# Sums of squares for three RMS norms: first chunks added on VectorE, handed to TensorE as two bf16 halves

### What does this kernel compute?

```python
def rms_norm(x, g):
    xf = x.astype(jnp.float32)
    y = xf * lax.rsqrt(jnp.mean(xf * xf, axis=-1, keepdims=True) + EPS)
    return (y * g.astype(jnp.float32)).astype(x.dtype)

for l in range(DEPTH):
    h = rms_norm(x, mix_norm[l])          # l = 1: the third norm that the change touches
    proj = h @ w_in[l]                    # q, k, v, u/v of the gating unit, branch gates
    ...                                   # attention branch, spatial gating branch
    merged = gates[..., :D_MODEL] * branch_a + gates[..., D_MODEL:] * branch_b
    x = x + merged @ w_out[l]
    h2 = rms_norm(x, ffn_norm[l])         # l = 0 and l = 1: the other two
    x = x + (jax.nn.silu(h2 @ w_gate[l]) * (h2 @ w_up[l])) @ w_down[l]
```

### What does the change do?

For each of the three norms and each tile, the first `summed[t]` chunks are no longer taken by TensorE one by one: 9, 10 and 11 chunks for the three tiles of layer 0's feed-forward norm, 5, 6 and 7 for layer 1's mixer norm, 8 and 9 for the two tiles of layer 1's feed-forward norm. ScalarE writes chunk 0's squares in 32 bits to a buffer for the sum (a temporary that is free at the time, or columns of a region of activations). VectorE adds each further chunk's bf16 squares to it, one group later, behind that group's residual add. After the last of them it rounds the sum to bf16 (the high half), subtracts that from the sum for the low half, and TensorE takes both halves with two matmuls against the ones, placed two groups after the last add. The chunks from `summed[t]` on go as before.

```diff
-def plan_norm(outs, lag, per_out, per_next, need):
+def plan_norm(outs, lag, per_out, per_next, need, summed):
     for i, (o, t) in enumerate(outs):
-        N.stat.setdefault(i + lag, []).append((o, t))
+        if o < summed[t]:
+            if o:
+                N.adds.setdefault(i + 1, []).append((o, t))
+            if o == summed[t] - 1:
+                N.stat.setdefault(i + 3, []).append((o, t))
+        else:
+            N.stat.setdefault(i + lag, []).append((o, t))
...
-        self.ffn_norm = plan_norm(self.outs, 1, 3, 4, need)
+        self.ffn_norm = plan_norm(self.outs, 1, 3, 4, need, ({0: 9, 1: 10, 2: 11}, {0: 8, 1: 9})[l])
...
-            self.next_norm = plan_norm(self.downs[NPART - 1], 2, 2, 16, {t: n + 1 + t for t in range(3)})
+            self.next_norm = plan_norm(self.downs[NPART - 1], 2, 2, 16, {t: n + 1 + t for t in range(3)},
+                                       {0: 5, 1: 6, 2: 7})
...
+    sum_hi, sum_lo = svt[:, 0:256].bitcast(BF16), svt[:, 256:512].bitcast(BF16)
...
+    def sum_of(N, t, n):
+        if N[1] == "ffn":
+            return tm[t][:, 0:n].rearrange("p (a n) -> p a n", a=2)
+        return chunks(1)[:, 2 * t:2 * t + 2, 768:1152].bitcast(F32)
...
-        def stat(N, t, o, n, count):
+        def stat(N, t, o, n, count, summed=0):
             name = (*N, t, "st")
-            if o == 0:
+            if o == max(summed - 1, 0):
                 bank_free(name)
+            if summed and o == summed - 1:
+                e.wait_ge(*C["halves", (*N, t)])
+                e.matmul(out=pv(name)[:, 0:n], lhsT=ones_bf[:], rhs=sum_hi[:, 0:n], start=True, stop=False)
+                e.matmul(out=pv(name)[:, 0:n], lhsT=ones_bf[:], rhs=sum_lo[:, 0:n], start=False, stop=False).then_inc(
+                    *C.up("pe_done", ("halvesfree", (*N, t)), ("ps", name)))
+                return
             e.wait_ge(*C["sq", (*N, t, o)])
...
+        def first_square(N, t, src, n):
+            e.activation(out=sum_of(N, t, n), in_=src.rearrange("p (a n) -> p a n", a=2), func=AF.Square).then_inc(
+                *C.up("act_done", ("sq", (*N, t, 0))))
...
                     e.wait_ge(*C["tmfree", P.tm.before[name]])
+                    if p == 0 and i < 3 and P.tm.slot[name] < L.nt:
+                        e.wait_ge(*C["halves", (l, "ffn", P.tm.slot[name])])
...
+            def add_squares(N, nm, i, halves):
+                for (o, t) in N.adds.get(i, []):
+                    n = L.tt[t][1]
+                    acc = sum_of(nm, t, n)
+                    e.wait_ge(*C["sq", (*nm, t, o)])
+                    e.wait_ge(*C.own("dve_done"))
+                    e.tensor_tensor(out=acc, in0=acc, in1=sqb[P.sq.slot[(*nm, t, o)]][:, 0:n].rearrange("p (a n) -> p a n", a=2), op=ALU.add).then_inc(
+                        *C.up("dve_done", ("sqfree", (*nm, t, o))))
+                    if o == N.summed[t] - 1:
+                        hi, lo = (v[:, 0:n].rearrange("p (a n) -> p a n", a=2) for v in (sum_hi, sum_lo))
+                        if halves:
+                            e.wait_ge(*C["halvesfree", halves[-1]])
+                        halves.append((*nm, t))
+                        e.wait_ge(*C.own("dve_done"))
+                        e.tensor_copy(out=hi, in_=acc).then_inc(*C.up("dve_done"))
+                        e.wait_ge(*C.own("dve_done"))
+                        e.tensor_tensor(out=lo, in0=acc, in1=hi, op=ALU.subtract).then_inc(*C.up("dve_done", ("halves", (*nm, t))))
...
                 e.tensor_tensor(out=xchunks(L.x_regions, o)[:, off:off + n], in0=pv(name)[:, 0:n], in1=xold(L, o)[:, off - base:off - base + n],
                                 op=ALU.add).then_inc(*C.up("dve_done", ("bank", name), ("xsum", k(-1, o, t)), ("xofree", k(o))))
+                add_squares(L.ffn_norm, (l, "ffn"), i, halves)
                 ffn_h(i)
```

More of the change, by code:

```diff
@@ L97 @@
     stt: dict = field(default_factory=dict)
-def plan_norm(outs, lag, per_out, per_next, need):
-    N = Norm()
+    summed: dict = field(default_factory=dict)
+    adds: dict = field(default_factory=dict)
+def plan_norm(outs, lag, per_out, per_next, need, summed):
+    N = Norm(summed=summed)
     end = {}
     for i, (o, t) in enumerate(outs):
-        N.stat.setdefault(i + lag, []).append((o, t))
+        if o < summed[t]:
[5 more added lines that the diff above has]
+            N.stat.setdefault(i + lag, []).append((o, t))
         end[t] = i
@@ L225, in __init__ @@
         self.bank, self.bank_before, self.held = {}, {}, {}
+        self.sum_home = {}
         self.proj = Ring([0, 1])
@@ L386, in walk @@
             self.op(L, ("out", o, t), self.group)
-            self.sq.take((l, "ffn", t, o))
+            if o:
+                self.sq.take((l, "ffn", t, o))
+            else:
+                self.sum_home[(l, "ffn", t)] = self.tm.held[t]
             for (so, st) in L.ffn_norm.stat.get(i, []):
@@ L398, in walk @@
                 if l == 0 and p == NPART - 1:
-                    self.sq.take((1, "mix", t, o))
+                    if o:
+                        self.sq.take((1, "mix", t, o))
                     for (so, st) in L.next_norm.stat.get(i, []):
@@ L705, in tensor_program @@
                     for (o, t) in P.layers[0].next_norm.stat.get(P.layers[0].next_norm_n + i, []):
-                        stat((1, "mix"), t, o, 384, NCH)
+                        stat((1, "mix"), t, o, 384, NCH, P.layers[0].next_norm.summed[t])
                 kv_group(L, 1)
@@ L788, in tensor_program @@
                 for (so, st) in L.ffn_norm.stat.get(i, []):
-                    stat((l, "ffn"), st, so, L.tt[st][1], NCH)
+                    stat((l, "ffn"), st, so, L.tt[st][1], NCH, L.ffn_norm.summed[st])
             n_outs = len(L.outs)
@@ L812, in tensor_program @@
                         for (so, st) in L.next_norm.stat.get(i, []):
-                            stat((1, "mix"), st, so, 384, NCH)
+                            stat((1, "mix"), st, so, 384, NCH, L.next_norm.summed[st])
     def scalar_program(e):
@@ L1029, in scalar_program @@
                 e.wait_ge(*C["xsum", k(-1, o, t)])
-                square((l, "ffn"), t, o, xchunks(L.x_regions, o)[:, off:off + n], n)
+                if o:
+                    square((l, "ffn"), t, o, xchunks(L.x_regions, o)[:, off:off + n], n)
+                else:
+                    e.wait_ge(*C["tmfree", P.sum_home[(l, "ffn", t)]])
+                    first_square((l, "ffn"), t, xchunks(L.x_regions, o)[:, off:off + n], n)
                 ffn_rstd(i)
@@ L1047, in scalar_program @@
                         e.wait_ge(*C["xsum", k(p, o, t)])
-                        square((1, "mix"), t, o, xchunks(L.x_regions, o)[:, off:off + n], n)
+                        if o:
+                            square((1, "mix"), t, o, xchunks(L.x_regions, o)[:, off:off + n], n)
+                        else:
+                            first_square((1, "mix"), t, xchunks(L.x_regions, o)[:, off:off + n], n)
                         for st in L.next_norm.rstd.get(i, []):
@@ L1276, in vector_program @@
                 gated(L, br, o, t)
+            def add_squares(N, nm, i, halves):
[15 more added lines that the diff above has]
+                        e.tensor_tensor(out=lo, in0=acc, in1=hi, op=ALU.subtract).then_inc(*C.up("dve_done", ("halves", (*nm, t))))
+            halves = []
             def ffn_h(i):
@@ L1318, in vector_program @@
                     if last and l == 0:
+                        add_squares(L.next_norm, (1, "mix"), i, halves)
                         for (st, c) in L.next_norm.stt.get(i, []):
```

### What did one profiled run look like?

One profiled execution on the slowest core, in us unless ns is written; L12 is line 12 of the kernel. 1 busy time (PEld: TensorE's weight loads), 2 busy tenths in 40 slices (PEclk: granted clock), 3 DMA queues, 4 the chain that ended last, 5 costly groups with the idle time before them and its releaser, 6 DMA issues.

```text
span 3488.9 us, 48466 instructions; the slowest of 8 cores (3479.3 to 3488.9 us)
## 1 busy us (share of the span) xinstructions
PE 3444.0 (99%) x18898; PEld 1807.9 (52%) x18898; DVE 996.5 (29%) x2039; ACT 616.1 (18%) x1078; POOL 134.1 (4%) x251
## 2 busy tenths in 40 slices
PE   7999999999999999999999999999999999999999
PEld 3455556666666666666665444444444444444444
DVE  5653432224122122121126733422230211202102
ACT  4662111112000000000013742111120000000000
POOL 0000000000000000000000000000000000000000
PEclk9999999999999999999999999999999999999999
DMA  8422453363334234334345233454534533534434
GB/s 205 83 49 40 71 106 67 70 134 64 70 70 85 55 61 85 62 62 77 62 113 123 61 61 73 85 110 82 129 60 80 90 73 63 88 71 79 80 72 122
DMA packets 50045, 287.42 MB, mean 82 GB/s; under 512 B 5536, under 2 KB 6048, under 8 KB 26656
## 3 DMA queue, kind: packets, MB, share of 16 engines
q0 software_dynamic: 35280, 235.03, 37.4%
q1 hardware_dynamic: 14544, 49.29, 4.3%
HBM read 501.48 MB, written 17.83 MB: 149 GB/s over the span
## 4 chain that ended last, share of the span: by engine, by line
PE 97%; ACT 1%; DMA 1%; DVE 1%; issue 1%; SPq 0%; DVEq 0%; ACTq 0%; POOLq 0%
PE ps L590 91%; PE ps L629 2%; PE ps L598 1%; PE ps L662 1%; PE ps L744 1%; DMA sb_R<-xt 0%; PE ps L749 0%; DMA sb_wsl<-wts 0%; PE ps L721 0%; DVE sb_R L1055 0%; PE ps L776 0%; PE ps L755 0%; ACT sb_R L907 0%; ACT L907 0%; ACT L875 0%
## 5 line engine op out<-in xcount | busy, mean ns | idle before, releaser
L590 PE MATMUL ps<-sb_R,sb_wsl 128*128 128x384 bf16 (+1 forms) x12800 | 2378.4, 347 | 0.7 <-DVE sb_CR L1228 0.5
L590 PEld LDWEIGHTS ps<-sb_R,sb_wsl 128*128 128x128 bf16 x12800 | 1250.1, 98 | 1094.8 <-issue 2.0
L590 PE MATMUL ps<-sb_CR,sb_wsl 128*128 128x384 bf16 (+1 forms) x3520 | 655.7, 347 | 0.0
L590 PEld LDWEIGHTS ps<-sb_CR,sb_wsl 128*128 128x128 bf16 x3520 | 344.4, 98 | 302.6
L1302 DVE TENSOR_TENSOR sb_CR<-ps,sb_tm 128x384 bf16<-128x384 f32 (+1 forms) x220 | 134.4, 611 | 1131.0 <-PE ps L590 1131.0
L1039 ACT ACTIVATE sb_tm<-ps 128x384 f32<-128x384 f32 (+1 forms) x220 | 117.4, 533 | 1637.6 <-PE ps L590 1632.5
L1316 DVE TENSOR_TENSOR sb_R<-ps,sb_R 128x384 f32<-128x384 f32 (+1 forms) x320 | 195.5, 611 | 442.5 <-PE ps L590 393.8
L590 PE MATMUL ps<-sb_wsl,sb_R 128*128 128x512 bf16 x1088 | 255.7, 384 | 4.1 <-DMA sb_wsl<-wts 3.2
L1335 POOL DMA_DIRECT2D sb_wsl<-wts x244 | 128.8, 528 | 3294.3 <-PE ps L590 2492.7
L855 ACT ACTIVATE sb_tm<-ps 128x384 f32<-128x384 f32 (+1 forms) x160 | 85.3, 533 | 604.0 <-PE ps L590 596.7
L590 PEld LDWEIGHTS ps<-sb_wsl,sb_R 128*128 128x128 bf16 x1088 | 106.2, 99 | 127.8 <-issue 11.7
(11 more groups left out here) (84 smaller groups left out, 867.8 us busy)
## 6 DMA issues: line engine op xcount, KB each, us to landing
sb_wsl<-wts POOLq DMA_DIRECT2D x180, 1024.0 KB, 9.4
sb_wsl<-wts POOLq DMA_DIRECT2D x64, 704.0 KB, 6.7
sb_R<-xt SPq DMA_DIRECT2D x12, 768.0 KB, 13.4
sb_CR<-x SPq DMA_DIRECT2D x16, 576.0 KB, 9.1
xs<-sb_R SPq DMA_DIRECT2D x16, 576.0 KB, 9.7
sb_CR<-xs SPq DMA_DIRECT2D x16, 512.0 KB, 8.5
out<-sb_R SPq DMA_DIRECT2D x32, 256.0 KB, 2.3
sb_R<-xt SPq DMA_DIRECT2D x1, 1024.0 KB, 22.7
```

Source lines behind the costliest of these rows:

```text
L590: mm = e.matmul(out=pv(full)[:, 0:n], lhsT=lt, rhs=rh, start=(i == 0), stop=(i == len(pairs) - 1))
```

### How fast was the old version?

| | |
|---|---|
| median of 3 runs | 3489.87 us (fastest 3489.84) |
| profiled execution, its own time | 3490.48 us |
| span of its slowest core | 3488.9 us (cores: 3479.3 to 3488.9) |
| mean granted TensorE clock of the cores | 0.997 to 0.999 |
| TensorE busy | 3444.0 us, 99% of the span, 18898 matmuls |
| VectorE busy | 996.5 us, 29%, 2039 instructions |
| ScalarE busy | 616.1 us, 18%, 1078 instructions |
| chain that ended last | TensorE 97% |

### What did the forecast say?

TensorE was taken to bound the kernel where the change acts; 36 matmuls at 0.162 us (5.8 us) and 13 at 0.216 us (2.8 us) gave 8.6 us less, so 3481.2 us, between 3479 and 3485 us.

### What happened to the run time?

| | before | after |
|---|---|---|
| median | 3490.48 us | 3482.91 us |
| profiled execution, its own time | 3490.48 us | 3482.85 us |
| span of the slowest core | 3488.9 us | 3481.3 us |
| spans of the other cores | 3479.3 to 3488.7 us | 3471.3 to 3477.1 us |
| TensorE busy, matmuls | 3444.0 us, 18898 | 3433.8 us, 18849 |

What follows compares the result with a forecast made beforehand.

Steps and rivals of the forecast that it cites:

- What bounds the kernel: In layers 0 and 1, TensorE bounds: groups and statistics' matmuls follow without a gap; no new wait of TensorE expected.
- The number of matmuls: Norm statistics: 30, 18, 17 removed, 6, 6, 4 added; net 24 and 12 of 384 columns, 13 of 512.
- The price of one: On TensorE, the distance between starts: 0.162 us per matmul of 384 columns, 0.216 us per matmul of 512.
- The sum: TensorE's saved matmuls: 5.8 us plus 2.8 us, together 8.6 us, all on the path that sets the end.
- VectorE's new work costs nothing: Tightest in the down projection: four operations at 0.56 us, some 2.6 us with handovers, fit before halves are wanted.
- The lag: In the down projection, halves are wanted only two groups later, after 3.6 us; five PSUM banks carry the late add.
- way to the slower side: Additions far over 0.56 us or late halves: TensorE waits over a group at each of eight tiles, ending near 3500 us.

### Why was the prediction right?

The kernel became faster by 7.6 us (3490.48 to 3482.91 us, ratio 0.9978, interval 0.9969 to 0.9987) because TensorE, which doesn't wait for the sums in the three stretches concerned (the output projections of both layers, from the first residual add to the first product of the feed-forward part, and layer 0's last down projection), has 49 matmuls less to issue there, and each is worth the distance between two starts. With those 49 put back as repeats of other matmuls, and everything else of the change left in, layer 0's last down projection took 93.11 us, exactly as before (91.16 us with the change), the two output projections took 135.04 and 121.01 us, their old lengths (135.20 and 121.24 us) less one repeat that lies outside the measured stretch, and the kernel took 3490.46 us. That is the cause of the measured gain, shown.

- **What bounds the kernel.** The prediction said that TensorE runs without a gap there. It held: before and after, the only wait of TensorE in the output projections and the last down projection is one of 0.2 us in layer 1, for a normalised chunk.
- **The number of matmuls.** It counted 65 removed and 16 added, 36 of 384 columns and 13 of 512 net. The profile counts 18898 before and 18849 after, 49 less.
- **The price of one.** It took 0.162 us for a matmul of 384 columns and 0.216 us for one of 512, from the starts in the timeline, not the 326 ns of a row's duration, which overlaps the next. The stretches became shorter by 3.90, 1.95 and 2.81 us, which is 0.1625 us for each of 24 and 12 and 0.216 us for each of 13. With 392 matmuls put back in place of the 49 the price stayed at 0.1625 and 0.2158 us. By the Trainium skill, "TensorE: Matmul & The Clock Gate", section "Wait — 56ns, not 53.3ns?", matmuls back to back start every N / 2.4 GHz plus about 2.5 ns at the full clock, which makes an estimate of 162.5 and 215.8 ns here; the traces agree with it, at 0.1625 and 0.2158 us.
- **The sum.** It gave 8.6 us and 3481.2 us; the three stretches gave 8.66 us on each core, and the time was 3482.91 us, 1.7 us more. The difference lies outside the change's stretches. The prediction started from a median of 3489.87 us, 0.6 us less than the profiled execution of before took (3490.48 us). From that execution to the profiled one after (3482.85 us) the slowest core gained 7.6 us and not 8.66 us: its first residual add came 1.4 us later than that of the slowest core before (706.65 against 705.23 us), and the time between layer 0's down projection and layer 1's output projection was 0.4 us shorter (587.32 against 587.71 us). Both times differ from core to core in either kernel, the first by 10 us, and the slowest core is one where it was long. The cores together gained 8.4 us in the mean of their spans (3483.6 to 3475.2 us). In that mean the time between the down projection and layer 1's output projection is 0.4 us longer after (587.1 to 587.5 us). The prediction had no term for that. About 0.35 us of that is one operation of VectorE in layer 1's attention, which begins later on every core (2.50 us idle before it in place of 2.15), with TensorE waiting; the same operation is as late with the 49 matmuls put back, and not late with three operations in place of each addition, so it isn't VectorE's load that delays it. Why it is late wasn't tried.
- **VectorE's new work costs nothing.** The prediction took each operation at 0.56 us and 2.6 us for the four at the end of a tile, against 3.6 us to the moment when the halves are wanted. Measured, at 384 columns, were 0.56 us for an addition or a subtraction, 0.36 us for the rounding and 2.35 us for the four, with 0.9 us left at the tightest tile. The additions were also done before the normalising starts, as predicted: in layer 0's output projection the last half was ready at 795.93 us and the first chunk was normalised from 816.93 us on. VectorE's busy time rose by 40.4 us, and none of it shows in the three stretches. It is free because it fits, not because VectorE's load never matters: with three operations in place of each addition, the two output projections, where a group takes 2.6 or 3.45 us, kept their lengths, and the down projection, where a group takes 1.8 us, became 9.5 to 10.9 us longer (3494.09 us for the kernel).
- **The lag.** The prediction relied on TensorE taking the two halves two groups after the group in whose turn VectorE makes them. With that lag taken out, TensorE waited at all eight tiles, 22.0 us together, and the kernel took 3511.01 us, slower than before the change (ratio 1.0054). The prediction's way to the slower side was of this kind: halves late by more than a group at the eight tiles, ending near 3500 us. That figure was low: waits of 2.5 to 3.1 us each, 0.9 to 1.5 groups, were enough for 3511 us, as a wait can also be followed by matmuls at a lower clock.

### What carries over to other kernels?

Where one engine never waits, an instruction taken from it is worth the distance between its starts, and work given to an idle engine is free as long as each period has room for it: here 8.66 us were taken from TensorE for 40.4 us on VectorE. Check the room in the shortest period, not on the average (VectorE was at 29%, and the 1.8 us groups of the down projection had room for one addition each, not for three), and give the handover between engines a lag: two groups were enough here, none was not, and one wasn't tried. To test a gain that is smaller than the scatter of the total time, measure the stretch in the trace between two instructions that both kernels have, and put the removed work back as harmless repeats.

### What did the runs show of the hardware?

A short wait of TensorE can cost more than itself. With the halves taken without the lag, a wait of 2.67 us was followed by 44 matmuls in 8.83 us on the slowest core, with a granted clock of 0.66 over the 5 us in which they began, and by the same 44 in 7.15 us on another core at a clock of 1.00. All eight cores had the same eight waits of 2.5 to 3.1 us, 64 in all, and matmuls took longer behind 17 of them: behind six of the slowest core's, and behind one or two of each other core's. On the slowest core the three stretches grew by 35.5 us. The eight waits account for 23.3 us of that, the growth where nothing slowed behind them (8.5, 8.2 and 6.6 us); the list of waits has 22.0 us, as it counts a wait from the modelled end of the last matmul, about 0.16 us after the next could have started. The 12.2 us left are 1.4 to 1.7 us behind each of four waits and 2.8 and 2.9 us behind the two of layer 1.

With VectorE's additions three times as long, a wait of 6.81 us ended at a clock of 0.50, the 1.2 GHz level, on the slowest core, and cost 1.8 us on the 22 matmuls behind it; on each of the eight cores the matmuls behind this wait, with the two on the halves, took 1.3 to 2.8 us longer than usual. Why one core fell to the lower level and another did not after the same wait wasn't tried here. By the Trainium skill, "TensorE: Matmul & The Clock Gate", section "What's actually happening", the array has these two levels, and being idle brings the lower one; both runs agree with that, as the matmuls there took longer only behind a wait.
